# The down projection of a SwiGLU feed-forward block as 2x2 block products, merged into the stream of the up projection

## The diff under test

Both products of the feed-forward block are 2x2 block products in one stream of 34 steps in each layer. A down step takes two output tiles (256 weight columns) over one chunk of G: chunks 0 and 1 are four pairs of tiles of G, chunk 2 is three. The steps of chunk 0 stand as a group of four after up step 8, three of chunk 1 after up step 16, and the fourth of chunk 1 with the four of chunk 2 at the end. A down product is 4 (or 3) blocks x 3 matmuls, so a layer has 4 output pairs x 11 pairs of G x 7 products x 3 = 924 matmuls for the down projection.

The activation blocks of the down product are G itself and its sums T1 to T4, high and low, 14 blocks for each pair of up steps; DVE and ACT form them after the gate (g_even, g_even_low, g_t2, g_odd, g_t2_low, g_t34_low; g_first, g_second, g_third). An up step gives its PG banks back (pg_free) when that is done. For up steps 0 to 15 the multiplication of the up rows by RSTD is left out; ACT copies these rows from PSUM to TB instead, and frees the M banks (m_free), and DVE multiplies the output rows of the down steps of chunks 0 and 1 by RSTD. Each down step adds its rows to the residual XT. The weights of the down steps come through the same slots and splits as those of the up steps. In each step A12 is split before S1. The new rows and their squares for the next norm come in the last four steps, and the first weight slot of the projection that follows in layer 1 is split in pieces. The core of the diff (... marks what is left out):

```diff
+def ups(a, b):
+    return [("up", p) for p in range(a, b)]
+def downs(c, *ms):
+    return [("down", c, m) for m in ms]
+STEP = (ups(0, 9) + downs(0, 0, 1, 2, 3) + ups(9, 17) + downs(1, 0, 1, 2)
+        + ups(17, 22) + downs(1, 3) + downs(2, 0, 1, 2, 3))
+NST = len(STEP)
+CHUNK = [(0, 4), (4, 4), (8, 3)]
...
-        _q += [(_p + 1, "A11")] * (_p + 1 < KF) + [(_p, "S4")]
-        _q += [(_p + 1, "S1"), (_p + 1, "A12")] * (_p + 1 < KF)
+        _q += [(_p + 1, "A11")] * (_p + 1 < NST) + [(_p, "S4")]
+        _q += [(_p + 1, "A12"), (_p + 1, "S1")] * (_p + 1 < NST)
...
-                par, other = (U0[name] + p) % 2, OTHER[op]
+            def product(p, op, qs=None):
+                par, other, nq = (U0[name] + p) % 2, OTHER[op], blocks(p)
+                    if what[0] == "down":
+                        j = CHUNK[what[1]][0] + q
+                        if what[2] == 0:
+                            pe.wait_ge(gp_ok.sem, 2 * KF * l + 4 * j + NO_OF_PAIR[other])
                     for n, w in ((0, wh), (1, wh), (0, wl)):
-                        mm = pe.matmul(bank, w[:, q * P:(q + 1) * P], x_part(other, n, q),
+                        x = x_part(other, n, q) if what[0] == "up" else g_part(j, other, n)
+                        mm = pe.matmul(bank, w[:, q * P:(q + 1) * P], x,
                                        start=op in ("A11", "S1", "S2") and q == 0 and n == 0 and w is wh,
-                                       stop=op in ("A12", "A22", "S4") and q == 3 and w is wl,
...
-                    elif p - 2 < LATE:
-                        pe.wait_ge(g_ready.sem, G0[f"down{l}"] + p - 1)
                     else:
-                        pe.wait_ge(t_gate.sem, KF * l + p - 1)
+                        pe.wait_ge(pg_free.sem, NST * l + p - 1)
                 if op == "S2" and p:
-                    pe.wait_ge(tile_out.sem, U0[name] + 2 * p + 1)
+                    pe.wait_ge(m_free.sem, NST * l + p)
...
+        def scaled_late(p):
+            return p < 2 * CHUNK[2][0]
...
+                if what[0] == "up":
+                    tile_out.n += 1
+                    u_add.n += 1
+                    dve.tensor_tensor(Y, Y, X1[:, :], ALU.add).then_inc(u_add.sem, 1)
+                    if scaled_late(what[1]):
+                        dve.sem_inc(tile_out.sem, 1)
+                    else:
+                        m_free.on(dve.tensor_tensor(halves(TB[:, :]), rows, halves(RSTD[:, :]), ALU.mult))
+                        dve.sem_inc(tile_out.sem, 1)
+                    return
                 u_add.on(dve.tensor_tensor(Y, Y, X1[:, :], ALU.add))
-                if p == 0:
-                    rstd(1)
-                tile_out.on(dve.tensor_tensor(halves(TB[:, :]), M[:, 2:4, 0:HALF], halves(RSTD[:, :]), ALU.mult))
-            def gate_rows(p):
+                down_rows(p, 2 * what[2] + 1, rows, m_free)
+            def down_rows(p, m, rows, free):
+                x = halves(XT[:, m, :])
+                if STEP[p][1] < 2:
+                    vec.on(dve.tensor_tensor(rows, rows, halves(RSTD[:, :]), ALU.mult))
+                    dve.wait_ge(vec.sem, vec.now)
+                dve.wait_ge(tile_out.sem, tile_out.now)
+                free.n += 1
+                tile_out.on(dve.tensor_tensor(x, x, rows, ALU.add))
+                dve.wait_ge(tile_out.sem, tile_out.now)
+                dve.sem_inc(free.sem, 1)
+            def upper_rows(p):
                 Z, both = turn(p)[2], sets((U0[name] + p) % 2)
                 wait_product(dve, l, p, "S4")
-                tile_out.on(dve.tensor_tensor(Z, Z, U2, ALU.add))
+                if STEP[p][0] == "up":
+                    tile_out.on(dve.tensor_tensor(Z, Z, U2, ALU.add))
+                    dve.wait_ge(tile_out.sem, tile_out.now)
+                    u_scaled.on(dve.tensor_tensor(both, both, halves(RSTD[:, :]), ALU.mult))
+                else:
+                    vec.on(dve.tensor_tensor(Z, Z, U2, ALU.add))
+                    dve.wait_ge(vec.sem, vec.now)
+                    down_rows(p, 2 * STEP[p][2], both, pg_free)
...
-            def g_low(p):
-                src = sets((U0[name] + p) % 2) if p < LATE else halves(GR[:, p, 1, :])
-                dve.wait_ge(a_ghi.sem, KF * l + p + 1)
-                g_ready.on(dve.tensor_tensor(halves(G[:, p, 1, :]), src, halves(G[:, p, 0, :].bitcast(F32)), ALU.subtract))
+            def g_even(p):
+                j, (e0, _, e1) = STEP[p][1] // 2, turn(p)
+                gp_wait(j, 1)
+                gp_raw.on(dve.tensor_tensor(e1, one_block(j, 12, True), e0, ALU.subtract))
+                dve.wait_ge(gp_raw.sem, gp_raw.now)
+            def g_even_low(p):
+                j = STEP[p][1] // 2
+                gp_wait(j, 2)
+                gp_ok.on(dve.tensor_tensor(g_block(j, 7, 2), sets((U0[name] + p) % 2), g_block(j, 0, 2).bitcast(F32),
+                                           ALU.subtract))
+                dve.wait_ge(gp_ok.sem, gp_ok.now)
+                dve.sem_inc(pg_free.sem, 1)
+                pg_free.n += 1
+            def g_t2(p):
+                j, (_, _, o1) = STEP[p][1] // 2, turn(p)
+                t2 = one_block(j, 13, True)
+                gp_raw.on(dve.tensor_tensor(t2, o1, t2, ALU.subtract))
+            def g_odd(p):
+                j, (o0, _, o1) = STEP[p][1] // 2, turn(p)
+                gp_wait(j, 3)
+                gp_ok.on(dve.tensor_tensor(g_block(j, 9, 2), sets((U0[name] + p) % 2), g_block(j, 2, 2).bitcast(F32),
+                                           ALU.subtract))
+                t3 = one_block(j, 12, True)
+                dve.tensor_tensor(t3, o1, t3, ALU.subtract)
+                dve.wait_ge(gp_raw.sem, gp_raw.now)
+                gp_raw.on(dve.tensor_tensor(one_block(j, 11, True), o0, one_block(j, 13, True), ALU.subtract))
+                dve.wait_ge(gp_raw.sem, gp_raw.now)
+                dve.sem_inc(pg_free.sem, 1)
+                pg_free.n += 1
+            def g_t2_low(p):
+                j = STEP[p][1] // 2
+                gp_wait(j, 4)
+                gp_ok.on(dve.tensor_tensor(one_block(j, 13), one_block(j, 13, True), one_block(j, 6).bitcast(F32), ALU.subtract))
+            def g_t34_low(p):
+                j = STEP[p][1] // 2
+                gp_wait(j, 5)
+                gp_ok.on(dve.tensor_tensor(g_block(j, 11, 2), g_block(j, 11, 2, True), g_block(j, 4, 2).bitcast(F32),
+                                           ALU.subtract))
+            def squares(p):
+                for x in range(2):
+                    n = 2 * (p - (NST - 4)) + x
+                    dve.wait_ge(a_sq.sem, 16 * l + 8 + n + 1)
+                    dve.wait_ge(acc_ok.sem, acc_ok.now)
+                    acc_ok.on(dve.tensor_tensor(ACC[:, :], ACC[:, :], SQD[:, n, :], ALU.add))
...
+                    if is_odd(p - 2):
+                        g_t34_low(p - 2)
+                    lower_rows(p - 1)
+                    upper_rows(p - 1)
-                    gate(p - 1)
-                if p < KF:
+                    if is_up(p - 1):
+                        gate(p - 1)
+                if is_odd(p - 1):
+                    g_t2(p - 1)
+                if p < NST:
+                if is_odd(p - 1):
+                    g_odd(p - 1)
+                elif is_up(p - 1):
+                    g_even(p - 1)
+                if p + 1 < NST:
                     dve_sum(dve, l, p + 1, "S1")
-                if 0 < p <= LATE:
-                    g_low(p - 1)
-                if p and p + 1 < KF:
+                if is_odd(p - 1):
+                    g_t2_low(p - 1)
+                elif is_up(p - 1):
+                    g_even_low(p - 1)
+                if p and p + 1 < NST:
                     dve_sum(dve, l, p + 1, "S3")
+                if p > NST - 4:
+                    if l:
...
+                if scaled_late(STEP[p][1]):
+                    act.wait_ge(tile_out.sem, U0[name] + 2 * p + 1 + 2)
+                    if STEP[p][1]:
+                        act.wait_ge(t_gate.sem, KF * l + STEP[p][1])
+                    plain(act)
+                    m_free.on(act.activation(halves(TB[:, :]), M[:, 2:4, 0:HALF], ACT.Copy))
+                act.wait_ge(u_scaled.sem, KF * l + STEP[p][1] + 1)
                 plain(act)
                 a_silu.on(act.activation(both, both, ACT.Silu))
-            def g_high(p):
-                src = sets((U0[name] + p) % 2) if p < LATE else halves(GR[:, p, 1, :])
-                act.wait_ge(t_gate.sem, KF * l + p + 1)
+            def high(dst, src):
                 plain(act)
-                a_ghi.on(act.activation(halves(G[:, p, 0, :]), src, ACT.Copy))
+            def g_first(p):
+                j, par = STEP[p][1] // 2, (U0[name] + p) % 2
+                if STEP[p][1] % 2:
+                    gp_wait(p, 2)
+                    high(g_block(j, 2, 2), sets(par))
+                else:
+                    act.wait_ge(t_gate.sem, KF * l + STEP[p][1] + 1)
+                    high(one_block(j, 12, True), PG[:, par, 1, 0:HALF])
```

(167 more changed lines are left out.)

228 lines of the change are left out of this document (132 added, 96 removed).

## What the kernel has to compute

```python
for layer in range(2):
    x = x + mixer[layer](rmsnorm(x, norm_mix[layer]))   # layer 0: convolution + chunk mixer; layer 1: sparse attention
    x = x + swiglu(rmsnorm(x, norm_ffn[layer]), w_ffn_in[layer], w_ffn_out[layer])
y = rmsnorm(x, norm_final)
# swiglu: silu(h @ w_in[:, :2816]) * (h @ w_in[:, 2816:]) @ w_out, with D = 1024, D_FF = 2816
```

## Where the time went without the edit

| | |
|---|---|
| timed runs, us | median 1315.72 (1315.66 to 1319.29, 3 runs) |
| profiled execution, span, us | 1315.0 |
| busy, share of the span | PE 96%, weight load 90%, POOL 62%, DVE 55%, ACT 49% |
| matmuls in the trace | 10,530 |
| idle time of PE before the matmuls of lines 477 and 862, by releaser | a few us in each group |

### Its profile

One profiled execution on the slowest core, in us unless ns is written; L12 is line 12 of the kernel. 1 busy time (PEld: TensorE's weight loads), 2 busy tenths in 40 slices (PEclk: granted clock), 3 DMA queues, 4 the chain that ended last, 5 costly groups with the idle time before them and its releaser, 6 DMA issues. The chain is left out here.

```text
span 1315.0 us, 27442 instructions
## 1 busy us (share of the span) xinstructions
PE 1268.5 (96%) x10530; PEld 1188.0 (90%) x10530; DVE 722.0 (55%) x1215; ACT 648.4 (49%) x1160; POOL 812.9 (62%) x703
## 2 busy tenths in 40 slices
PE   6999999999999999999999998989999999999997
PEld 6999999999999999999987555657999999999997
DVE  5448587777776222221746777654877777761112
ACT  5412367776775333311223566643677767753332
POOL 7435358888888666644411554541588888886662
PEclk8999999999999999999999999999999999999999
DMA  5222223343333333335875042031233433423331
GB/s 185 97 90 72 98 65 98 102 123 98 97 110 86 88 88 88 118 97 147 204 153 105 18 139 70 1 89 33 65 97 106 120 98 97 114 82 90 98 98 65
DMA packets 211067, 127.87 MB, mean 97 GB/s; under 512 B 31868, under 2 KB 206004, under 8 KB 210958
## 3 DMA queue, kind: packets, MB, share of 16 engines
q1 hardware_dynamic: 210958, 126.40, 34.6%
HBM read 117.82 MB, written 5.38 MB: 94 GB/s over the span
## 5 line engine op out<-in xcount | busy, mean ns | idle before, releaser
L2205 POOL TENSOR_TENSOR WL<-WR,WH 128x512 fp32r<-128x512 f32 x236 | 318.6, 1382 | 272.5 <-ACT WH L537 272.5
L477 PE MATMUL PG<-G,WH 128*128 128x260 f32 x1856 | 298.7, 283 | 3.2 <-POOL WL L2205 3.2
L477 PEld LDWEIGHTS PG<-G,WH 128*128 128x128 f32 x1856 | 253.2, 188 | 5.8 <-POOL WL L2205 5.4
L537 ACT ACTIVATE WH<-WR 128x2048 fp32r<-128x2048 f32 x59 | 112.9, 1914 | 285.4 <-PE PG L477 249.7
L477 PE MATMUL PG<-H,WH 128*128 128x260 f32 x1312 | 216.8, 287 | 5.9 <-POOL WL L2205 3.8
L862 PE MATMUL M<-HB,WH 128*128 128x260 f32 x1056 | 196.4, 284 | 3.4 <-DVE TA L912 2.1
L477 PEld LDWEIGHTS PG<-H,WH 128*128 128x128 f32 x1312 | 181.1, 190 | 7.4 <-POOL WL L2205 3.9
L477 PE MATMUL PG<-G,WL 128*128 128x260 f32 x928 | 186.8, 282 | 0.0
L714 POOL TENSOR_TENSOR WL<-WR,WH 128x512 fp32r<-128x512 f32 x132 | 170.2, 1302 | 20.6 <-ACT WH L706 20.6
L862 PEld LDWEIGHTS M<-HB,WH 128*128 128x128 f32 x1056 | 162.4, 188 | 5.4 <-POOL WL L714 3.2
L1345 POOL TENSOR_SCALAR PB<-PB,ST,GT 128x512 f32<-128x512 f32 (+3 forms) x128 | 80.5, 639 | 124.8 <-DVE ST L1803 124.4
(11 more groups left out here) (291 smaller groups left out, 2405.4 us busy)
## 6 DMA issues: line engine op xcount, KB each, us to landing
WR<-in_w_ffn_in SPq DMA_DIRECT2D x88, 512.0 KB, 4.7
WR<-in_w_in SPq DMA_DIRECT2D x32, 512.0 KB, 4.6
WR<-in_w_ffn_out SPq DMA_DIRECT2D x32, 384.0 KB, 4.0
WR<-in_w_ffn_out SPq DMA_DIRECT2D x32, 320.0 KB, 3.3
WR<-in_w_in SPq DMA_DIRECT2D x18, 256.0 KB, 4.0
WR<-in_w_out SPq DMA_DIRECT2D x8, 512.0 KB, 3.9
PST<-in_cache_kv SPq DMA_DIRECT2D x32, 128.0 KB, 2.3
WR<-in_w_out SPq DMA_DIRECT2D x16, 256.0 KB, 5.1
```

Source lines behind the costliest of these rows:

```text
L477: mm = pe.matmul(PG[:, par, hf, 0:HALF], w, x, start=(first and at_k == 0 and n == 0), stop=(last and at_k == nk - 1 and n == 2))
L537: w_hi.on(act.activation(WH[:, b, :], WR[:, b, :], ACT.Copy))
L2205: low = pool.tensor_tensor(WL[:, b, c:c + 512], WR[:, b, c:c + 512], WH[:, b, c:c + 512].bitcast(F32), ALU.subtract)
```

## A guess before measuring

PE was taken to bound both changed stages, by its number of matmuls and any new waits. 1315.7 - 31.5 (matmuls removed) + 9 (up-step stalls) + 1.5 (end) = 1294.7; predicted 1294 us, range 1284 to 1308.

## Timing with the edit

New time over old: 1.0249, so slower.

The kernel after takes 1349.46 us (median, 1349.17 to 1351.62) where the kernel before takes 1315.7 us: ratio 1.0249, 95% interval 1.0233 to 1.0265, slower by 33.8 us.

The account below looks back on a forecast made before the run.

Parts of the forecast that it names:

- The saving: Down stage: matmuls fall from 1,056 to 924 a layer, 264 fewer in all at 0.119 us, 31.5 us removed.
- DVE and ACT come to about 9 of 10 us a step, which still fits: Up steps: with the added short operations, both engines still fit within the 10.0 us that PE takes.
- the slow operations whose inputs both lie in SBUF: Up-step pairs: two added DVE operations read SBUF alone; such a one took 1.78 us, its PSUM form 0.69 us.
- The chains I named: Up steps: two chains become about as long as PE's time for them; stall 0.2 us in each of 44 steps.
- the chain from S4 to the free PG banks: Up steps, S4's end to A11 after next: about 5 us of work plus waits in line, against 5.7 us available.
- the M banks that wait for ACT: Up steps: these banks wait for an ACT copy queued behind two weight splits of 0.62 us.
- 9 us for all up steps: Up steps: total stall of PE, 0.2 us in each of 44 steps.
- 1.5 us at the end: End, where two output tiles finish together: 1.5 us added.
- The strongest way against me: Up steps: long chains or POOL's queue cost 0.8 us in each of 44, 35 us; about 1321 us; slower: chance 0.07.
- POOL's queue: Up steps: POOL, busy 88% before, might set the step; one of two possible causes of 0.8 us lost a step.

## Afterwards

### Why the prediction was wrong

I had forecast 1294 us; the change takes 1349.5 us, 33.8 us more than before. The main cause: DVE does its work in program order, and the change put the new operations of the odd up steps ahead of U3, the sum that product A22 needs. In ten steps of each layer PE stood until U3 was done; these steps took 11.6 to 12.1 us in place of 10.05 us. With U3 put ahead of the S3 sum and the low part of T2 after it, and DVE's low parts no cheaper, the kernel took 1331.1 us; with the low part of T2 moved one step further, the ten steps took 10.2 to 10.9 us and the kernel 1323.5 us. The work was that of the change in both.

- **The saving was right.** 132 matmuls a layer at 0.119 us are gone, 31.5 us. Steps without new work beside them run at 10.06 to 10.17 us for 84 matmuls, three-block steps at 7.55 us for 63. With U3 ahead, the low part of T2 later, the squares for the next norm summed by PE and only three low parts left in the last steps, the kernel took 1306.0 us, faster than before.
- **"DVE and ACT come to about 9 of 10 us a step, which still fits" is the step that failed.** From it I took it that DVE's results come in time but for two chains, at 0.2 us a step. The load does fit: over 22 us of up steps in the kernel that takes 1306.0 us DVE is busy 16.9, ACT 17.7 and POOL 18.5 us, as much as in the change or more, with PE full. But a sum of busy time says nothing of when a result is there. U3 has one product, 1.4 us, between its input (S3) and its reader (A22). In the change the S1 sum, the low part of T2 and the S3 sum stood ahead of it, and DVE came to U3 2.1 us after S3 was done. I had named the slow operations whose inputs both lie in SBUF, but priced them as load; here one of them, the low part of T2, took 1.16 us beside POOL where it takes 0.42 us without, and so made 0.7 of these 2.1 us.
- **The chains I named were the wrong ones, or came second.** I put 0.2 us a step on the chain from S4 to the free PG banks and on the M banks that wait for ACT. The M banks cost almost nothing: PE waits 0.2 us in all for that copy. The PG banks do cost, but behind U3: with the low parts of T2, T3 and T4 moved behind U3 the kernel took 1339.5 us, and A11 then waited up to 0.7 us for these banks in eleven steps of layer 0. I priced 9 us for all up steps; the slow steps, with the first down step of the last chunk, lost 37.5 us.
- **"1.5 us at the end" left out the work for the next norm; it measured 28 us.** The last four steps hold, besides their own sums, the low parts of the new rows (layer 0) or the sums of squares (layer 1). Each pair takes 1.7 to 3.0 us in DVE's order ahead of U3, in steps of 7.54 us of PE, and in layer 1 DVE twice waited 1.2 us more for ACT's squares. The last three of the 34 steps lost 6.6 us in layer 0 and 9.6 us in layer 1. In layer 0 the eight sums of squares were done only after the stream, in 9.9 us, and the stages from there to layer 1's feed-forward block took 409.4 us in place of 399.9; the end of the kernel grew by 2.7 us. With this work put behind the stream the last two steps fell to 7.5 and 10.3 us, but most came back as a later norm (1343.8 us). With the squares summed by PE in 16 matmuls a layer, and three of layer 0's eight low parts left in the last steps, the kernel took 1333.9 us.
- **The strongest way against me had the right kind and too small a chance.** I wrote that the chains or POOL's queue might cost 0.8 us in each of 44 up steps, 35 us. The measured loss has another shape (1.6 us or more in every second one, and the ends), and POOL's queue was not it: PE waited 2.6 us, in four waits, for POOL's low parts in the two streams, POOL itself stood idle 61.7 us between 210 and 560 us waiting for ACT's high parts, and it was as busy in the kernel that takes 1306.0 us.

What is left: 1306 us is still 22 us over 1315.7 less 31.5 us. The first down step of a chunk, where the low part of T2 could not be put off, takes 10.7 to 10.9 us, the others up to 0.5 us too much, and the projection behind layer 0's stream still waits for the norm (5.4 us in two waits). These were not tried further.

### What to carry to other kernels

Where PE takes the results of a second engine in a fixed order, write down for every result the product that makes its input and the product that reads it, and put new work on that engine into the gaps in which it waits, not where its code is convenient; a busy share of 75% is no proof that it fits. When one wait is taken away, look at once for the next one behind it: here three stood in a row (U3, the PG banks, then, with a careless order, U2), and each run showed the next by name. Work for the following stage that is put into the last steps costs what it takes there, and again as a late start if it is put behind them; giving the sums to the engine that would otherwise wait, with most low parts put behind the steps, was worth 15 us.

### What the runs showed of the hardware that I had not expected

What an operation of DVE with both inputs in SBUF took went by the POOL operations beside it. For 128 x 260 it was 1.16 us (mean of ten) where POOL ran nearly all the time, 0.54 us (mean of ten) where the two mostly met for 0.2 us, 0.44 us at about 0.15 us and 0.42 us where they did not meet. For 128 x 520 it was 0.69 us where they did not meet and 1.27 us (mean of ten) where POOL ran throughout. POOL loses too: its 1.30 us operation took 1.75 us when it met a DVE operation of 1.40 us. I had the first half of this from the rows of before; that it can be chosen by place, with no other change, I had not seen. The Trainium skill says so ("SBUF — State Buffer", Who interferes with whom): a DVE instruction with two SBUF inputs contends with a GpSimd instruction that reads SBUF. The trace agrees, 0.42 against 1.16 us.

In the change, PE's granted clock fell to 1.2 GHz for 3.4 us after long waits in the last steps: from 537.5 us in layer 0 (wait of 2.1 us), and from 1308.9 and 1322.5 us in layer 1 (the first after the longest wait, 2.9 us). The first of these (start and end, us; busy us and count of PE, its weight load, DVE, ACT and POOL; the granted clock, 0.50 of full; DMA):

```profile
537.50:540.90 3.40, 3.40 (x18) 3.40 (x17) 2.12 (x4) 2.22 (x5) 2.93 (x4) 0.50 0.01 2
```

The step in which it lies, the last but one of layer 0, is 3.9 us too long: 2.4 us stand at the wait, and 1.6 us are 16 matmuls that start 0.217 us apart in place of 0.120. The length of a wait alone did not decide it: with the low parts moved behind U3, the starts of two matmuls lay 2.1 us apart at the same place of both layers, before S3 of the first down step of the last chunk, and the clock stayed at 2.4 GHz in layer 0 and fell 1.5 us later in layer 1. With the squares summed by PE that step of the change has no such wait, and the clock holds up to the end of the stream.
